# A two-block transformer kernel: the first norm moved behind the products, small tables loaded by rows, attention stages shifted, 64-row products alternated

**Profiler page.** The page is one execution under the profiler, slowest core; times in us unless marked ns, Lnnn a source line. Parts: engine busy times, 40 slices in busy tenths (PEclk is TensorE's granted clock), DMA queues, the critical chain, the costliest instruction groups (busy, mean ns, idle before and its releaser), DMA issues.

```text
span 3259.9 us, 32744 instructions
## 1 busy us (share of the span) xinstructions
PE 2782.5 (85%) x12704; PEld 1998.1 (61%) x12704; DVE 1667.5 (51%) x2452; ACT 837.0 (26%) x1219; POOL 697.3 (21%) x647
## 2 busy tenths in 40 slices
PE   4999999999999999979987088778887787777779
PEld 4888789988999888777786033333333333333347
DVE  3444455544455554434557955555455555555544
ACT  3444444443444444314442000000000000000023
POOL 0000000000000000000000255555554655555500
PEclk9999999999999999878998598988989899889889
DMA  5445455555565556512341599999999999999963
GB/s 175 155 143 168 137 186 181 181 194 194 183 185 189 191 185 220 143 55 77 124 140 48 206 388 421 422 422 422 422 422 414 422 422 422 422 422 422 422 239 117
DMA packets 234671, 839.68 MB, mean 258 GB/s; under 512 B 21691, under 2 KB 29195, under 8 KB 168252
## 3 DMA queue, kind: packets, MB, share of 16 engines
q0 software_dynamic: 73728, 536.90, 39.6%
q1 hardware_dynamic: 154188, 298.44, 28.0%
q10 hardware_dynamic: 6640, 2.70, 0.3%
HBM read 835.86 MB, written 2.13 MB: 257 GB/s over the span
## 4 chain that ended last, share of the span: by engine, by line
PE 62%; DMA 13%; DVE 9%; issue 7%; POOL 6%; ACT 2%; ACTq 1%; POOLq 0%; DVEq 0%
DMA big<-in_peer_u,idxc 13%; PE bank L1744 12%; PE bank L1354 8%; PE bank L1357 7%; PE bank L1356 7%; PE bank L1376 7%; PE bank L1378 7%; PE bank L1380 7%; DVE big L1283 2%; POOL idxc L1790 2%; POOL big L1799 2%; POOL vrows L1806 1%; PE bank L1566 1%; PE bank L1689 1%; PE bank L1691 1%
## 5 line engine op out<-in xcount | busy, mean ns | idle before, releaser
L1744 PE MATMUL bank<-vrows,eacc 128*128 128x512 f32 x2048 | 1002.1, 650 | 355.8 <-DVE eacc L1296 355.6
L808 DVE TENSOR_TENSOR wl<-raw,wh 128x1024 fp32r<-128x1024 f32 (+1 forms) x544 | 653.3, 1210 | 775.6 <-ACT wh L489 775.5
L1744 PEld LDWEIGHTS bank<-vrows,eacc 128*128 128x128 f32 x2048 | 418.6, 209 | 939.2 <-issue 674.9
L1283 DVE CUSTOM_DVE_ANT_0 big<-big,tmp 128x2048 f32<-128x2048 f32 x256 | 576.4, 2290 | 584.7 <-DMA big<-in_peer_u,idxc 584.5
L489 ACT CAST wh<-raw 128x1024 fp32r<-128x1024 f32 (+1 forms) x544 | 559.9, 1036 | 799.6 <-PE bank L1357 427.8
L1376 PE MATMUL bank<-Ah,wh 128*128 128x256 f32 x1792 | 508.7, 284 | 5.0 <-DVE Al L798 5.0
L1378 PE MATMUL bank<-Al,wh 128*128 128x256 f32 x1792 | 507.8, 283 | 0.0
L1380 PE MATMUL bank<-Ah,wl 128*128 128x256 f32 x1792 | 507.8, 283 | 0.0
L1376 PEld LDWEIGHTS bank<-Ah,wh 128*128 128x128 f32 x1792 | 344.9, 192 | 5.7 <-issue 5.6
L1378 PEld LDWEIGHTS bank<-Al,wh 128*128 128x128 f32 x1792 | 344.8, 192 | 0.1
L1380 PEld LDWEIGHTS bank<-Ah,wl 128*128 128x128 f32 x1792 | 344.8, 192 | 0.0
(11 more groups left out here) (241 smaller groups left out, 2322.3 us busy)
## 6 DMA issues: line engine op xcount, KB each, us to landing
raw<-in_mlp_w SPq DMA_DIRECT2D x128, 1024.0 KB, 5.3
raw<-in_sb_w_qkv SPq DMA_DIRECT2D x48, 1024.0 KB, 5.2
raw<-in_w_in SPq DMA_DIRECT2D x28, 1024.0 KB, 5.0
raw<-in_sb_w_o SPq DMA_DIRECT2D x16, 1024.0 KB, 5.0
raw<-in_w_out SPq DMA_DIRECT2D x16, 1024.0 KB, 5.1
raw<-in_peer_w_q SPq DMA_DIRECT2D x16, 1024.0 KB, 5.0
raw<-in_ple_w_gate SPq DMA_DIRECT2D x16, 1024.0 KB, 5.0
big<-in_peer_u,idxc POOLq DMA_INDIRECT x256, 13.2
```

Source lines behind the costliest of these rows:

```text
L808: V_.tensor_tensor(wlv[hq % 4][:, :, 0:width], raw_half[hq][:, :, 0:width], whf[hq % 4][:, :, 0:width], ALU.subtract).then_inc(split_done, 1)
L1283: V_.tensor_tensor_reduce(out=ubuf[g][b], in0=ubuf[g][b], in1=xn[:, m, :], scale=1.0, scalar=0.0, op0=ALU.mult, op1=ALU.add, accum_out=hcu ...
L1744: mm = nc.tensor.matmul(banks[4 * m + n][:, :], diag[g][b], vbuf[g][b][:, n * 512:n * 512 + 512], start=False, stop=last and g == GROUPS - ...
```

**Timings so far.**

| what | value |
|---|---|
| median of 3 executions | 3264.51 us (3263.86 to 3267.88) |
| the profiled execution's own time | 3261.71 us |
| its span, first to last instruction | 3259.9 us |
| PE busy | 2782.5 us (85%) |
| PEld busy | 1998.1 us (61%) |
| DVE busy | 1667.5 us (51%) |
| ACT busy | 837.0 us (26%) |
| POOL busy | 697.3 us (21%) |
| mean granted clock of TensorE, as a share of full speed | 0.929 |

**Task.**

```python
def rms_norm(x, g):
    xf = x.astype(jnp.float32)
    y = xf * lax.rsqrt(jnp.mean(xf * xf, axis=-1, keepdims=True) + RMS_EPS)
    return (y * g.astype(jnp.float32)).astype(x.dtype)

# first block: stick-breaking attention, 16 heads of 128, then a squared-ReLU MLP
a = rms_norm(h, norm_mix)
q, k, v = split(a @ w_qkv)                        # 2048 -> 3 x 2048
z = einsum('bqhd,bkhd->bhqk', q, k) * 128 ** -0.5
log_one_minus = where(mask, -softplus(z), 0.0)    # mask: key < query
after = cumsum(log_one_minus, reverse=True) - log_one_minus
A = where(mask, exp(log_sigmoid(z) + after), 0.0)
h = h + einsum('bhqk,bkhd->bqhd', A, v) @ w_o
h = h + square(relu(rms_norm(h, norm_mlp) @ w1)) @ w2

# second block, its compressed attention branch: 32 rows of 64 per block and group
flat = blocks_of(kv) + pos                        # (15 blocks, 4 groups, 32 * 64)
k_cmp = rmsnorm(gelu(flat @ w1 + b1) @ w2)        # and v_cmp, without the norm
logit_c = einsum('bqgrd,bcgd->bgrqc', q, k_cmp) + bias
```

**Change tried.** Four edits go together.

1. *Tables by rows.* The pooling scale, the two biases and the two position tables are loaded row by row into the same scratch as the gains, and the one transpose of the gains (80 rows before, 124 after) turns them all; `psc`, `b1c` and `posT` become columns of `gT`. The loads of the final norm's gain, of the relative bias and of the two head norms' gains are issued by ACT behind its first four casts.
2. *The first norm behind the products.* x is loaded in four column tiles; PE transposes x itself, tile by tile, and `Ah` and `Al` are x times the gain. The squares follow on ACT between the casts of units 4 and 5 of the first job. From `rstd` DVE makes two diagonal matrices, PE multiplies them by ones (in the Q job, ahead of its unit 7), and DVE copies the result: `rbc` holds each token's factor along the columns on all partitions. Q's evacuation multiplies by the scale and `rbc`; K's evacuation moves from ACT to DVE and multiplies by `rbc`; V's multiplies by `rstd`.
3. *Stages shifted.* The loop over two iterations becomes four groups written out. The scores stand at the V job's unit 2, the masked logits and the soft-plus behind its unit 5, the values of a group at the next Q job's unit 3 (for the last group, the first output job's unit 3), the log weights and the exponent ahead of the next Q job's unit 4, and the outputs' high and low parts behind that job.
4. *64-row products alternated.* In the compression and the compressed scores, the product of the lower 64 rows and that of the upper 64 follow each other in turn.

The diff, cut to its core (in ACT's part and DVE's, the bodies of moved helpers are left out; they are the same but for the loop's offsets):

```diff
@@ sync
-            sp.dma_start(xr, a["x"].rearrange("(m p) d -> p m d", p=P)).then_inc(x_landed, 16)
-            with sp.Fori(0, 2) as i:
-                for g in range(2):
-                    for w in range(3):
-                        job(J_QKV + 3 * g + w, a["sb_w_qkv"], i * 1024 + w * D + g * 512, d=i * 6)
+            for n in range(NT):
+                cols = slice(n * 512, n * 512 + 512)
+                sp.dma_start(xr[:, :, cols], a["x"].rearrange("(m p) d -> p m d", p=P)[:, :, cols]).then_inc(x_landed[n], 16)
+            for g in range(SB_GROUPS):
+                for w in range(3):
+                    job(J_QKV + 3 * g + w, a["sb_w_qkv"], w * D + g * 512)
@@ scalar
-            act.dma_start(gbc[:, :], a["final_norm"].rearrange("(o d) -> o d", o=1).broadcast_to((P, D))
-                          ).then_inc(gbc_landed, 16)
...
-                for v, name in enumerate(("cmp_k", "cmp_v")):
-                    act.dma_start(posT[v * DK:(v + 1) * DK, :], a[name + "_pos"].rearrange("l d -> d l")
-                                  ).then_inc(small_landed, 16)
-                    act.dma_start(b1c[:, 2 * v:2 * v + 2], a[name + "_b1"].rearrange("(h p) -> p h", p=P)
-                                  ).then_inc(small_landed, 16)
-                act.dma_start(psc[:, :], a["pool_scale"].rearrange("(c p) -> p c", p=P)).then_inc(small_landed, 16)
+            act.dma_start(tmp[80:88, 0:P], a["pool_scale"].rearrange("(c p) -> c p", p=P)).then_inc(gain_landed, 16)
+            for v, name in enumerate(("cmp_k", "cmp_v")):
+                act.dma_start(tmp[88 + 2 * v:90 + 2 * v, 0:P], a[name + "_b1"].rearrange("(h p) -> h p", p=P)
+                              ).then_inc(gain_landed, 16)
+                act.dma_start(tmp[92:124, v * DK:(v + 1) * DK], a[name + "_pos"]).then_inc(gain_landed, 16)
...
-            for n in range(NT):
-                tile_squares(n, ss)
-            root(0)
-            first(J_QKV)
-            take_transposed(X["norm0"], 0)
+            take_tile("norm0", 0, 0)
+            take_tile("norm0", 0, 1)
+            conv(J_QKV, 0)
+            take_tile("norm0", 0, 2)
+            conv(J_QKV, 1)
+            take_tile("norm0", 0, 3)
+            conv(J_QKV, 2)
+            conv(J_QKV, 3)
...
+            for g in range(SB_GROUPS):
+                jq = J_QKV + 3 * g
+                if g:
+                    values_evac(g - 1)
+                    weights_exp(g - 1)
+                for hq in range(4, 8):
+                    if g == 0 and hq < 6:
+                        for n in range(2 * hq - 8, 2 * hq - 6):
+                            tile_squares(n, ss, spare[n])
+                    conv(jq, hq)
+                if g:
+                    outputs_hi(g - 1)
+                else:
+                    root(0)
+                first(jq + 1)
+                second(jq + 1)
+                first(jq + 2)
+                second(jq + 2, between=lambda: softplus_log(g), at=5)
+                first(jq + 3)
+            values_evac(3)
+            weights_exp(3)
@@ vector
+            def row_factors():
+
+                rms(0, 8)
+                for m in range(MT):
+                    V_.tensor_scalar(big[:, 2048 + m * P:2048 + (m + 1) * P], ident, rstd[:, m:m + 1], None, ALU.mult
+                                     ).then_inc(diag_made, 1)
+                dve.wait_ge(rbc_summed, 1)
+                V_.tensor_copy(rbc[:, :], banks[4][:, 0:S]).then_inc(rbc_ready, 1)
+                dve.wait_ge(rbc_ready, 1)
...
+            for g in range(SB_GROUPS):
+                jq = J_QKV + 3 * g
+                if g:
+                    log_weights(g - 1)
+                second(jq)
+                if g:
+                    take_outputs(g - 1)
+                else:
+                    row_factors()
+                first(jq + 1)
...
+                dve.wait_ge(parts_used, used(jq))
...
+                second(jq + 1)
+                first(jq + 2)
+                dve.wait_ge(parts_used, used(jq + 1))
+                for b in range(2):
+                    V_.tensor_tensor(kT[:, 2 * b:2 * b + 2, :], banks[2 * (ka % 2) + b][:, :].rearrange(
+                        "p (h s) -> p h s", h=2), rows, ALU.mult).then_inc(acc_evac[ka % 2], 1)
+                second(jq + 2, between=lambda: masked_logits(g), at=5)
+                dve.wait_ge(soft_ready, 3 * g + 3)
+                V_.scalar_tensor_tensor(sp, zm, 0.0, ee, ALU.max, ALU.add).then_inc(sp_ready, 1)
+                first(jq + 3)
+            log_weights(3)
@@ tensor
-            pe.wait_ge(gain_landed, 16 * 5)
-            nc.tensor.transpose(aux(0)[:, 0:80], tmp[0:80, 0:P], ident[0:80, 0:80]).then_inc(aux_done, 1)
-            turn_stream(X["norm0"], 0)
+            pe.wait_ge(gain_landed, 16 * 10)
+            nc.tensor.transpose(aux(0)[:, 0:124], tmp[0:124, 0:P], ident[0:124, 0:124]).then_inc(aux_done, 1)
+            for n in range(NT):
+                pe.wait_ge(x_landed[n], 16)
+                turn_tile("norm0", n)
...
+                def in_q_job(hq):
+                    if g == 0:
+                        wait_aux_evac(pe, X["norm0"] + hq)
+                        if hq == 7:
+                            row_factors()
+                    elif hq == 3:
+                        sb_values(g - 1)
+
+                def in_v_job(hq):
+                    if hq == 2:
+                        sb_scores(g)
+
+                cols_job(J_QKV + n, A_QKV + n, before=in_q_job)
+                cols_job(J_QKV + n + 1, A_QKV + n + 1)
+                rows_job(J_QKV + n + 2, A_QKV + n + 2, before=in_v_job)
+                sb_suffix(g)
...
-                for h in range(2):
-                    for l in range(CMP_L):
+            for h in range(2):
+                for l in range(CMP_L):
+                    for v in range(2):
+                        rows = slice(v * DK, (v + 1) * DK)
...
+            for n in range(MT * R * 2):
+                q, r, j = n // (2 * R), n // 2 % R, n % 2
+                o = q * P + (2 * r + j) * CPAD
+                for l in range(2):
+                    rows = slice(l * DK, (l + 1) * DK)
```

More of the change, by code:

```diff
@@ L273, in build @@
         gain_landed = sem("gain_landed")
-        x_landed = sem("x_landed")
+        x_landed = [sem(f"x_landed{n}") for n in range(NT)]
+        diag_made = sem("diag_made")
+        rbc_summed = sem("rbc_summed")
+        rbc_ready = sem("rbc_ready")
         small_landed = sem("small_landed")
@@ L514, in take_transposed @@
                                          scale=gT[:, 16 * gain + c:16 * gain + c + 1]).then_inc(a_hi, 1)
-            act.wait_ge(x_landed, 16)
+            spare = [[big[:, 3072 + n * 1024 + m * 512:3584 + n * 1024 + m * 512] for m in range(MT)] for n in range(NT)]
             wait_aux_evac(act, X["gain"])
-            for n in range(NT):
-                tile_squares(n, ss)
-            root(0)
-            first(J_QKV)
-            take_transposed(X["norm0"], 0)
[L526 to L565, removed]
-                weights_exp(1)
-                outputs_hi(1)
@@ new lines, in outputs_hi, with softplus_log @@
+            def outputs_hi(g):
+                for h in range(4):
+                    k = X["sb"] + 12 * g + 8 + h
+                    act.wait_ge(aux_done, k + 1)
+                    nc.scalar.copy(O_[0][:, 4 * g + h, :], aux(k)[:, 0:S]).then_inc(o_hi, 1)
+            def softplus_log(g):
+                wait_aux_evac(act, X["sb"] + 12 * g + 3)
+                nc.scalar.activation(ee, zm, ACT.Abs).then_inc(soft_ready, 1)
+                act.wait_ge(soft_ready, 3 * g + 1)
+                nc.scalar.activation(ee, ee, ACT.Exp, scale=-1.0).then_inc(soft_ready, 1)
+                act.wait_ge(soft_ready, 3 * g + 2)
+                nc.scalar.activation(ee, ee, ACT.Ln, bias=1.0).then_inc(soft_ready, 1)
@@ new lines, in values_evac @@
+            def values_evac(g):
+                va = A_QKV + 3 * g + 2
+                act.wait_ge(parts_used, used(J_QKV + 3 * g + 2))
+                for m in range(MT):
+                    nc.scalar.activation(V[:, m, :], banks[2 * (va % 2) + m][:, :], ACT.Copy, scale=rstd[:, m:m + 1]
+                                         ).then_inc(acc_evac[va % 2], 1)
+            for g in range(SB_GROUPS):
[17 more added lines that the diff above has]
+                first(jq + 3)
@@ new lines, in _ @@
+            V_.tensor_copy(gT[:, :], aux(X["gain"])[:, 0:124]).then_inc(aux_evac[X["gain"] % 4], 1)
+            take_tile("norm0", 0, H_NORM0, 0)
+            take_tile("norm0", 0, H_NORM0, 1)
+            conv(J_QKV, 0)
+            take_tile("norm0", 0, H_NORM0, 2)
+            conv(J_QKV, 1)
+            take_tile("norm0", 0, H_NORM0, 3)
+            conv(J_QKV, 2)
+            conv(J_QKV, 3)
+            def row_factors():
+                rms(0, 8)
+                for m in range(MT):
+                    V_.tensor_scalar(big[:, 2048 + m * P:2048 + (m + 1) * P], ident, rstd[:, m:m + 1], None, ALU.mult
```

(23 more changed lines are left out.)

156 lines of the change are left out of this document (62 added, 94 removed).

**After the run.** The edit saved 2.3% of the run time.

The kernel after takes 3187.72 us (median of four, 3184.54 to 3190.64) where before takes 3264.19 us beside it: a ratio of 0.9768, 95% interval 0.9752 to 0.9784, 76.5 us. The forecast was 3190 us.

What follows compares the result with a forecast made beforehand. It took the path through TensorE, running streamed-weight products almost without a gap, to set the end, so early gains arrive undiminished. Start 26, attention 29 and alternating products 19 make 74 us: 3187.5 us profiled, 3190 us median, range 3180 to 3215.

Steps and rivals of the forecast that it cites:

- The forecast case: Whole kernel: start, attention and alternating products together win 74 us, giving 3190 us; chance 0.55.
- The start: Ahead of TensorE's first weight product: it comes near 20.0 us, not 48.80; 28.8 us less 2.8 given back, 26 us won.
- the near bound: Small table loads at the start: 6.6 us from last issue to landing, so landed at some 12.8 us.
- The slow clock of the first unit: First Q job: TensorE starts at the low level after idling, so 24 products at twice their time cost 2.4 us.
- DVE's wait for the sum over the diagonal: End of first Q job: DVE stands some 2 us, covered by about a microsecond; without cover up to 2 us shows.
- The attention: First attention, stages shifted: 13.3 and 5.7 us of waits, 8 of slow scores and values, 2 of slow products; 29 us won.
- The thin margin in the V job: V job's seventh unit: low part ends at 17.8 us, TensorE arrives at 18.9, a margin of about a microsecond.
- new waits: Rival: shifted stages wait at seventh units, or tables land late; 10 to 20 us given back, 3200 to 3210 us; 0.10.
- The alternating products: Compression and compressed scores: halves run side by side, both times halve, 20.7 us less 1.35 lost; 19 us won.
- No overlap: Rival in the alternating products: weight loads go in line, 20.7 us less won, 3211 us; chance 0.27.
- slower by emptying the array: Rival in the 320 alternated records: array empties at each change of half, some 77 us more, 3288 us; chance 0.03.
- Weights pacing the start: Rival in the first jobs: products start early but stall on weight transfers, some 3200 us; chance 0.05.

Runs made afterwards that it cites:

- the run with tables alone: The kernel before with small tables loaded by rows and four other loads behind ACT's first casts, the norm staying in front: 3254.26 us, ratio 0.9961.
- The last kernel: The kernel after with compressed values in four alternated 32-row bands, an early ACT copy preloading the function table, and output casts and low parts moved ahead: 3177.53 us.
- Both reversals: Two runs on the kernel after: first, scores, masked logits and soft-plus at their old places, 3223.66 us; second, values straight behind the suffix sums, 3204.08 us.
- four bands: The kernel after with the compressed branch's values cut to each group's 32 nonzero rows, four groups alternated, a bank each: 3180.15 us, ratio 0.974.
- Part 4 alone: The kernel before with only the two loops of 64-row products alternated, in the compression and compressed scores: 3249.35 us against 3267.22 us, ratio 0.995.

**Why the prediction was right, point by point.**

The forecast case came true, and its sum to the expert rows was 74 us against 78.0 by the milestones; nearly all of the difference lies in the first term. The terms:

- *The start*, 26 us forecast, 29.4 measured. The first product came 0.9 us earlier than forecast: the tables landed at 11.04 us, not 12.8, 5.4 us behind the last issue where the near bound had 6.6. And of the 2.8 us to be given back only 0.3 was. The slow clock of the first unit, put at 2.4 us (24 products at twice 0.12 us would be 2.9), was not paid: after's first products run at the full pace, 25 records in 3 us. A row spoke against that term: in before, too, the first job keeps 1.00 from its first product on, straight behind the slow transposes. It is not always so, as the run with tables alone shows with its 0.50. What I left out cost the other way: ACT loads its function table (1.28 us at 12.42) only behind the wait for the first transpose. The last kernel, which preloads it, won 1.0 us.
- *DVE's wait for the sum over the diagonal.* It stood 5.0 us, not 2, and its first low part of the K job still ended about a microsecond ahead of TensorE: the cover held.
- *The attention*, 29 us forecast, 29.4 measured. By the starts of the stages in the two profiles, 18.9 us are waits (19.0 forecast), 8.3 slow scores and values (8) and 1.1 slow products in the V jobs (2); the rest lies in pieces of some tenths. Both reversals show the mechanism: the waits return where the stages go back, and with them the slow clock, which adds between a third and a little over half of the waits' length again (3.4 us to 9.8 in the values, 12.5 to 22.5 with the scores). The reversals alone come to 35.8 and 14.5 us, more than the part won, since with K's evacuation on DVE the old place of the scores waits 3.85 us, not 2.15, and since the second reversal puts all four groups' values behind their suffix sums, where before had two there.
- *The thin margin in the V job.* Its microsecond was taken in the first group, where the soft-plus needs one more function table; that row and the seventh unit's low part, in the timeline of after:

```profile
77.07 1.28 ACT L546 ACT_TABLE_LOAD   x1
...
83.62 2.36 DVE L819 TENSOR_TENSOR wl<-raw,wh 128x1024 fp32r<-128x1024 f32 x2 [8.09 <-ACT wh L483]
```

  The first low part of these two ends near 84.8 us; TensorE came to its unit at about 84.6. The first group's V job with its scores takes 24.83 us (65.65 to 90.48) and the second's 24.43 (142.63 to 167.06): 0.4 us of the rival "new waits", and no more.
- *The alternating products*, 19 us forecast, 18.9 measured (19.9 less 1.0 for the evacuations). Here the forecast stood on a choice between ends, not on a row, and that the full overlap came was a bet that held. The row that spoke against it, a pace that does not follow the moving columns, was read rightly: the weight columns set it. What it could not show is that loads of different halves overlap. The Trainium skill, "TensorEngine Tiling (Array Packing)", section "Key Properties", has it so, and the runs agree: 0.111 us a record in each half, two halves at once, and four bands at once at 3.69 us. For the load itself "TensorE: Matmul & The Clock Gate", section "LDWEIGHTS (loading the stationary operand)", also of the Trainium skill, agrees that columns count and rows don't: 128 columns about 0.11 us by 64 or by 128 rows, 64 columns 0.060 us. Its figure is for no particular level of the clock, and in the runs the level counts: at the low one the 128 columns take 0.20 us (64 records in 13.02 us).
- *No overlap* (0.27) and *slower by emptying the array* (0.03) fell with the profile after. *Weights pacing the start* (0.05) fell as well: DMA share 0.67 in the first two jobs and not one wait.

**What to carry to other kernels.**

An idle stretch of TensorE can cost more than its length: in these runs waits of 2 to 4 us brought slow products that on the mean cost between a third and a little over half as much again, though behind some waits of 2.4 us there were none. So a short stage on another engine is best put where TensorE has work on both sides of it. Products of 64 or 32 rows that lie on the path are worth alternating between bands where their pace follows the weight columns and not the moving ones, here up to 128 of them. Each band had a bank of its own in these runs; two bands in one bank were not tried. And a table of a few KB should be loaded by rows and turned by a product that is there anyway: issued element by element, one of 1 KB kept ACT's queue for 12.41 us. Not every such load did: of the five, the two of the biases took 12.41 and 5.62 us to issue, the others, of 4 and 8 KB, 0.49 to 1.40 us. Whether the two are slow by themselves or stood behind the position table issued just ahead of each is not shown.

**What the runs showed of the hardware that was not expected.**

- Less streaming took more time (one profile): the compression in line with 64 moving columns took 49.75 us, with 128 columns 28.45 us, because the granted clock fell from about 1.00 to 0.50; alternated, the 64 columns kept 1.00 and took 14 us.
- The order need not be one and one: turns of two products were as good (14.50 us in the compression), turns of four cost 1 us in 7 in the scores.
- Whether the first job starts at the high or the low level is not fixed by the program ahead of it. Part 4 alone has the start of before to the instruction; the first 3 us of the Q job hold 25 records in before and 14 in that run:

```profile
47.87:50.87 3.00, 3.00 (x14) 1.00 0.00 0
```

  With tables by rows alone it is 14 too, at a price of 2.4 us; in the ten profiles that begin as after does it is 22 to 25. What decides it was not tried. The granted clock reads 1.00 in that row in spite of the half pace, as it does over the first transposes of before (37 to 40 us, 0.21 us each, where those of the second norm take 0.10), so at the start the pace of the records is the surer sign.
